# RWKV time mixing: values and u of a head on opposite partition halves, so that state and output products run over 128 rows

## The chip, the cores and the metric

The kernel runs on one core of one Trainium2 chip. The metric is the device time of one execution in microseconds (us). The core has a matrix engine (TensorE; PE for its products, PEld for its weight loads), VectorE (DVE), ScalarE (ACT), GpSimd (POOL) and a queue that issues DMAs (SP). TensorE reads its operands from SBUF and writes only to PSUM, whose 128 partitions hold 8 banks of 512 float32 values.

## The reference, cut to what matters

A hybrid block (attention, SSD, RG-LRU) is followed by two decoder layers. Each layer mixes 256 tokens in three branches (retention, RWKV-7, short convolution), merges them and ends with a mixture of 32 experts. What the change touches is the recurrence of RWKV-7, with 8 heads of 64 dimensions:

```python
def time_step(state, inp):
    rt, wt, ktt, vt, kht, at = inp
    sk = jnp.einsum('bhvk,bhk->bhv', state, kht)
    state = (state * wt[:, :, None, :]
             - sk[..., None] * (at * kht)[:, :, None, :]
             + vt[..., None] * ktt[:, :, None, :])
    return state, jnp.einsum('bhvk,bhk->bhv', state, rt)
```

## The kernel before

The kernel runs this recurrence in 4 chunks of 64 tokens (`NC`, `CHUNK`). A tile that holds heads has 128 partitions and an index j of 0 to 3; the lower 64 partitions are head 2j and the upper 64 head 2j + 1 (`HALVES`). Within a chunk the keys are rescaled by their decays into `kap` (from k) and `bet` (from a times kappa-hat), and the queries into `ar` (q = 0: alpha, q = 1: rho). `rwkv_inputs` (L1758) makes them, and turns the values to token rows in `v_tok`. `rwkv_chunks` (L1929) then does, per layer:

- m = alpha times beta for all chunks (L1958); "grams" of beta (rho only) and kappa (alpha and rho) against the queries (L1974), which DVE masks into `gram` (`mask`, L2128); `kap` and `bet` turned to token rows (`turn`, L1363), which ACT copies into `kb_tok`.
- the inverse of a unit triangular 64 by 64 matrix of each head and chunk: blocks of 16 on DVE (L2137 to L2191, with `mask(0)` to `mask(3)` in between), then two levels by products (L2005, L2015, L2021), ACT storing `z` and DVE `inv`.
- the chain over chunks c = 0 to 3: the right-hand side x (L2041, and from c = 1 the state's part L2043), u = inverse times x (L2052), stored negated by DVE (L2206); the next state s (L2059 values, from c = 1 L2061 the old state by an identity, L2062 u), scaled by DVE into `s0` (L2211), which the next chunk's x waits for; the outputs y (L2066 values, from c = 1 L2068 state, L2069 u), copied by ACT.

A float32 product is two PE instructions, each with its own weight load. Each product of the recurrence uses 64 rows and 64 columns of the array: a head whose operands lie on the lower half of the partitions writes to the lower half of PSUM. Loops alternate the two halves (`n ^ b`, `q ^ b`), so that consecutive products lie on opposite corners of the array.

While one of these products waits for another engine, TensorE works ahead on projections of later columns (`y.fill`, L1415, 128 rows by 128 columns of weights, 256 columns of tokens): `FILLS` gives 44 instructions in "base", and 4, 4 and 2 after the x, u and y products of each chunk. The count of this work is fixed; what is not done in a fill is done behind the recurrence. SP's queue loads weights (L1479) and late pieces of another matrix (L1659) as places come free; the loads behind the recurrence wait for products of TensorE, and the late pieces from the third on wait for the last y.

Every layer ends with the experts (L2827, 128 rows by 32 columns), whose weights stream in by DMA.

Of the kernel before, what the change touches and what calls it, by code (L numbers as in the profile page):

```python
# [11 lines left out]
ALU = mybir.AluOpType  # L12
# [3 lines left out]
P = 128  # L16
# [30 lines left out]
N_M = MW // P  # L47
# [10 lines left out]
CHUNK = 64  # L58
# [1303 lines left out]
def turn(nc, k, out, src, half, by="ident_64"):  # L1362
    return nc.tensor.matmul(out, src, k.const(by)[half, :], start=True, stop=True)  # L1363
# [394 lines left out]
def rwkv_inputs(k, y, block):  # L1758
# [103 lines left out]
    def _(dve):  # L1862
# [41 lines left out]
        for j in range(N_M):  # L1904
# [19 lines left out]
        dve.wait_ge(sem.v_turned, past.v_turned + 1)  # L1924
        nc.vector.tensor_copy(k.v_tok[:, :, :, :].rearrange("p (b c) j d -> p b (c j d)", b=2), k.ps[:, 6:8, :]
                              ).then_inc(sem.v_ready, 1)


def rwkv_chunks(k, y, block):  # L1929


    nc, sem, past = k.nc, y.sem, y.past
    ar, kap, bet, v_tok, gram, m, inv, z = k.ar, k.kap, k.bet, k.v_tok, k.gram, k.m, k.inv, k.z
    block_m, x, u, s0, kb_tok = k.block_m, k.x_rhs, k.u, k.s0, k.kb_tok
    all16 = lambda t: t.rearrange("p c j s -> p (c j) s")
# [14 lines left out]
    def _(pe):  # L1950
# [11 lines left out]
        for c in range(NC):  # L1962
            if c == 1:
                pe.wait_ge(sem.v_ready, past.v_ready + 1)
            if c == NC - 1:
                pe.wait_ge(sem.m_stored, past.m_stored + 1)
            t = times(c)
            for n in range(2):
                for j in range(N_M):
                    for b, src in enumerate((bet, kap)):  # L1970
                        h = HALVES[n ^ b]
                        out = k.ps[h, gram_bank[c] + b, j * P:(j + 1) * P].rearrange("p (q t) -> p q t", q=2)
                        q = slice(1 - b, 2)
                        ins = nc.tensor.matmul(out[:, q, :], src[h, j, t], ar[h, j, q, t], start=True, stop=True)  # L1974
            ins.then_inc(sem.gram_done, 1)

        pe.wait_ge(sem.gram_masked, past.gram_masked + 2)
        for n in range(2):
            for c in range(2):
                for j in range(N_M):  # L1980
                    for b, src in enumerate((kap, bet)):
                        h = HALVES[n ^ b]
                        ins = turn(nc, k, k.ps[h, 2 + b, spot(c * N_M + j)], src[h, j, times(c)], h)
            for j in range(N_M):
                for b, src in enumerate((kap, bet)):
                    h = HALVES[n ^ b]
                    ins = turn(nc, k, k.ps[h, 6 + b, spot(j)], src[h, j, times(2)], h)
        ins.then_inc(sem.kb_turned, 1)
# [42 lines left out]

        own = [(HALVES[q ^ b], b, i, 2 * b + i) for q in range(2) for i in range(2) for b in range(2)]
        for c in range(NC):
# [3 lines left out]
            else:  # L2037
                pe.wait_ge(sem.z_stored, past.z_stored + 2 * len(LEVELS))
            for h, b, i, j in own:
                out = k.ps[h, 2 + b, spot(i)]  # L2040
                ins = nc.tensor.matmul(out, gram[h, c, 1, j, 0, :], v_tok[h, c, j, :], start=True, stop=c == 0)  # L2041
                if c:
                    ins = nc.tensor.matmul(out, ar[h, j, 0, t], s0[h, c, j, :], start=False, stop=True)  # L2043
# [5 lines left out]
            else:  # L2049
                pe.wait_ge(sem.level_done, past.level_done + 2 * len(LEVELS))  # L2050
            for h, b, i, j in own:
                ins = nc.tensor.matmul(k.ps[h, 4 + b, spot(i)], inv[h, 1, c, j, :], x[h, j, :], start=True, stop=True)  # L2052
            ins.then_inc(sem.u_done, 1)
            y.fill(pe, f"solved{c}")
            pe.wait_ge(sem.u_stored, past.u_stored + c + 1)
            if c < NC - 1:
                for h, b, i, j in own:
# [6 lines left out]
            for h, b, i, j in own:  # L2064
# [54 lines left out]
    def _(dve):  # L2119
# [3 lines left out]
        def mask(c):  # L2123
            dve.wait_ge(sem.gram_done, past.gram_done + c + 1)
            for b in range(2):
                q = slice(1 - b, 2)
                masks = k.const("kap_masks").rearrange("p (o q c) -> p o q c", o=1, q=2).broadcast_to([P, N_M, 2, CHUNK])
                ins = nc.vector.tensor_tensor(gram[:, c, b, :, q, :],  # L2128
                                              k.ps[:, gram_bank[c] + b, :].rearrange("p (j q t) -> p j q t", j=N_M, q=2)[:, :, q, :],
                                              masks[:, :, q, :], ALU.mult)  # L2130
            ins.then_inc(sem.gram_masked, 1)
# [892 lines left out]
def memory_map(k):  # L3024
# [4 lines left out]
    def at(name, kb, shape, dt=F32):  # L3029
        return k.nc.alloc_sbuf_tensor_at(name, [P, *shape], dt, offset=base + int(kb * 1024))  # L3030
# [4 lines left out]
    k.kap, k.bet = at("kappa", 36, [N_M, S]), at("beta", 40, [N_M, S])  # L3035
    k.v_tok = at("rwkv_v", 44, [NC, N_M, CHUNK])
    k.chunk_ends = at("chunk_ends", 119, [NC - 1, N_M])
# [8 lines left out]
    k.z, k.block_m = at("z_inv", 76, [NC, N_M, CHUNK]), at("level_blocks", 80, [2, NC, N_M, CHUNK])  # L3046
    k.x_rhs, k.u = at("x_rhs", 88, [N_M, CHUNK]), at("u_neg", 89, [NC, N_M, CHUNK])
    k.base_diag, k.base_turned = at("base_diagonal", 119.25, [BASE, 2 * BASE]), at("base_turned", 121.25, [BASE, 2 * BASE])
    k.base_neg, k.base_inv = at("base_negated", 89, [BASE, BASE]), at("base_inverse", 90, [BASE, BASE])
    k.base_products, k.base_half = at("base_products", 91, [512]), at("base_half", 88, [64])  # L3050
    k.base_out, k.base_back = at("base_out", 76, [2, BASE, 2 * BASE]), at("base_back", 93, [2, BASE, 2 * BASE])
# [244 lines left out]
```

## Time and profile before

| | |
|---|---|
| median of 3 runs | 1906.79 us (1905.43 to 1912.23) |
| the profiled execution, its own time | 1912.72 us |
| its span, first to last instruction | 1910.9 us |
| busy in the span | PE 84%, PEld 57%, DVE 29%, ACT 16%, POOL 1% |
| DMA | 586.85 MB, mean 307 GB/s |
| mean granted TensorE clock | 0.917 of full speed |

A group in the trace is named by line, engine and operation, with out<-in tiles. For PE, `64*64 64x64` is rows * columns of the array and then the moving operand, partitions x elements. Times are from the span's start. RWKV's recurrence lies at 336 to 403 us in the first layer and at 1151 to 1216 us in the second.

### The profile page before, as it was taken

What the parts mean: (1) busy time and instruction counts of PE and PEld (TensorE: products, weight loads), DVE (VectorE), ACT (ScalarE), POOL (GpSimd) and SP (SyncE); (2) the same over time, 40 slices, a digit from 0 to 9 for tenths busy, and PEclk for the clock granted to TensorE, in tenths of its full rate; (3) what the DMA queues carried; (4) which work ended last, traced back from release to release, by engine and by line L of the source; (5) the groups of instructions that cost most, each with busy time, mean ns of one, the idle gap of its engine ahead of it and who ended that gap; (6) DMA issues with size and microseconds to landing.
All of it is one profiled execution on the core that took longest, in us unless ns stands there. A gap on an engine that the chain in (4) does not pass through costs nothing.

```text
span 1910.9 us, 24021 instructions
## 1 busy us (share of the span) xinstructions
PE 1611.3 (84%) x10672; PEld 1081.4 (57%) x10672; DVE 550.0 (29%) x1101; ACT 312.8 (16%) x615; POOL 19.1 (1%) x26
## 2 busy tenths in 40 slices
PE   8999999999999976666567798999999866666676
PEld 7786878878888832222122387788887322221222
DVE  6786755556311210100000255311112100000001
ACT  2433314122101110000000242221011000000001
POOL 0010000100000000000000001000000000000000
PEclk9999999999999998878787899999998988787888
DMA  8797743158586499999999941234864999999996
GB/s 321 265 356 272 286 149 127 45 209 319 198 341 269 173 425 434 430 429 433 430 431 430 401 157 46 91 131 176 349 266 162 427 429 435 429 431 432 430 429 289
DMA packets 89108, 586.85 MB, mean 307 GB/s; under 512 B 10223, under 2 KB 13225, under 8 KB 67753
## 3 DMA queue, kind: packets, MB, share of 16 engines
q1 hardware_dynamic: 87952, 581.21, 75.2%
q10 hardware_dynamic: 1049, 4.06, 0.6%
q8 instruction: 87, 1.43, 0.3%
q14 instruction: 20, 0.16, 0.0%
HBM read 584.17 MB, written 1.08 MB: 306 GB/s over the span
## 4 chain that ended last, share of the span: by engine, by line
PE 49%; DMA 32%; DVE 3%; issue 1%; ACT 1%; SPq 0%; ACTq 0%; DVEq 0%
DMA expert_halves<-in_w_exp_down 31%; PE ps L1415 11%; PE ps L2827 9%; PE ps L2407 9%; PE ps L2422 4%; PE ps L2452 3%; PE ps L2850 3%; PE ps L1418 1%; DMA late_ada<-in_w_ada 1%; PE ps L2806 1%; PE ps L1406 1%; PE ps L2005 0%; PE ps L2015 0%; DVE gram L2128 0%; DVE base_products L2173 0%
## 5 line engine op out<-in xcount | busy, mean ns | idle before, releaser
L2827 PE MATMUL ps<-expert_halves,gathered 128*32 128x512 f32 x2048 | 316.5, 773 | 191.2 <-DMA expert_halves<-in_w_exp_up 115.5
L2827 PEld LDWEIGHTS ps<-expert_halves,gathered 128*32 128x32 f32 x2048 | 78.3, 136 | 415.2 <-issue 200.1
L1415 PE MATMUL ps<-h,ring 128*128 128x256 f32 x1152 | 261.0, 383 | 0.0
L1415 PEld LDWEIGHTS ps<-h,ring 128*128 128x128 f32 x1152 | 215.8, 190 | 35.3 <-issue 4.4
L2999 DVE TENSOR_TENSOR gate_up_rows<-gate_up_rows,ps 128x512 f32<-128x512 f32 x16 | 11.0, 688 | 723.3 <-PE ps L2827 723.3
L2827 PE MATMUL ps<-expert_halves,gate_up_turned 128*32 128x512 f32 x1008 | 142.6, 715 | 72.2 <-DMA expert_halves<-in_w_exp_down 64.4
L2407 PE MATMUL ps<-h,ring 128*128 128x256 f32 x768 | 166.8, 379 | 0.0
L2407 PEld LDWEIGHTS ps<-h,ring 128*128 128x128 f32 x768 | 145.8, 190 | 20.2 <-issue 0.4
L294 PE MATMUL ps<-u,ring 128*128 128x256 f32 x640 | 143.5, 381 | 0.0
L294 PEld LDWEIGHTS ps<-u,ring 128*128 128x128 f32 x640 | 120.1, 190 | 19.3 <-issue 3.7
L2827 PEld LDWEIGHTS ps<-expert_halves,gate_up_turned 128*32 128x32 f32 x1008 | 33.9, 128 | 169.3 <-issue 79.9
L2422 PE MATMUL ps<-y_branches,ring 128*128 128x256 f32 x384 | 83.9, 379 | 0.0
L2422 PEld LDWEIGHTS ps<-y_branches,ring 128*128 128x128 f32 x384 | 73.0, 190 | 9.9
L2935 ACT ACTIVATE gathered<-ps,row_mod 128x128 f32<-128x128 f32 x64 | 24.1, 457 | 315.8 <-PE ps L2806 315.8
L351 DVE SCALAR_TENSOR_TENSOR ada_sum<-ada_ring,c_silu,ada_sum 128x1024 f32<-128x1024 f32 x56 | 73.9, 1320 | 4.0 <-DMA ada_ring<-in_w_ada 2.2
L2806 PEld LDWEIGHTS ps<-pick,h_tok 128*128 128x128 f32 x512 | 59.6, 194 | 17.9 <-issue 17.9
L2806 PE MATMUL ps<-pick,h_tok 128*128 128x128 f32 x512 | 63.9, 282 | 0.3 <-DVE pick L2756 0.2
L2850 PE MATMUL ps<-scatter,lora 128*128 128x256 f32 x256 | 59.9, 386 | 0.7 <-ACT lora L2969 0.7
L2452 PE MATMUL ps<-merged,ring 128*128 128x256 f32 x256 | 59.5, 384 | 0.0
L2850 PEld LDWEIGHTS ps<-scatter,lora 128*128 128x128 f32 x256 | 47.2, 190 | 21.4 <-issue 14.1
L1101 PE MATMUL ps<-mix,ring 128*128 128x256 f32 x256 | 56.7, 381 | 0.0
L2480 ACT ACTIVATE gates<-ps,layer_cols 128x256 f32<-128x256 f32 x48 | 22.8, 475 | 198.7 <-PE ps L2407 198.7
(500 smaller groups left out, 1505.9 us busy)
## 6 DMA issues: line engine op xcount, KB each, us to landing
expert_halves<-in_w_exp_gate SPq DMA_DIRECT2D x30, 4096.0 KB, 43.0
expert_halves<-in_w_exp_up SPq DMA_DIRECT2D x30, 4096.0 KB, 43.3
expert_halves<-in_w_exp_down SPq DMA_DIRECT2D x24, 4096.0 KB, 44.2
ring<-in_w_in SPq DMA_DIRECT2D x31, 2048.0 KB, 9.0
ada_ring<-in_w_ada SPq DMA_DIRECT2D x32, 1024.0 KB, 7.4
ring<-in_w_gate SPq DMA_DIRECT2D x12, 2048.0 KB, 8.3
expert_halves<-in_w_exp_down SPq DMA_DIRECT2D x10, 2048.0 KB, 10.0
late_ada<-in_w_ada SPq DMA_DIRECT2D x16, 1024.0 KB, 10.8
```

Source lines behind the costliest of these rows:

```text
L294: ins = nc.tensor.matmul(k.ps[0:w, t % 2, 0:S], slab[:, j, c:c + w], k.u_in[:, j, :], start=j == 0, stop=j == ND - 1)
L351: ins = nc.vector.scalar_tensor_tensor(acc, w, c, acc, ALU.mult, ALU.add)
L1101: ins = nc.tensor.matmul(k.ps[:, 3 + j // 2, j % 2 * S:(j % 2 + 1) * S], slab[:, m, j * P:(j + 1) * P], mix[:, 4 * OUT_ROWS[n] + m, :], st ...
L1415: ins = nc.tensor.matmul(k.ps[:, IN_BANK[t], 0:S], slab[:, j, c:c + w], k.h[:, j, :], start=j == 0, stop=j == ND - 1)
L2407: ins = nc.tensor.matmul(k.ps[:, t % 4, 0:S], slab[:, i, j % 4 * P:(j % 4 + 1) * P], k.h[:, i, :], start=i == 0, stop=i == ND - 1)
L2422: ins = nc.tensor.matmul(k.ps[:, 4 + t % 4, 0:S], slab[:, i, j * P:(j + 1) * P], k.y[:, BRANCHES[n], i, :], start=i == 0, stop=i == N_M - 1)
L2452: ins = nc.tensor.matmul(k.ps[:, j % 2, 0:S], slab[:, i, j % 4 * P:(j % 4 + 1) * P], merged[:, i, :], start=i == 0, stop=i == ND - 1)
L2480: nc.scalar.activation(gates[:, j, :], k.ps[:, t % 4, 0:S], ACT.Sigmoid, bias=cols["b_gate"][:, b:b + 1]).then_inc(sem.gate_stored, 1)
L2806: ins = nc.tensor.matmul(k.ps[:, bank, j % 4 * P:(j % 4 + 1) * P], h2_tok[:, t, j, :], picks[:, q % 2, t, :], start=t == 0, stop=t == NT - 1)
L2827: ins = nc.tensor.matmul(k.ps[r, bank, :], left[:, at + j, r], rows[:, i, :], start=begin and at + j == 0, stop=end == at + j)
L2850: ins = nc.tensor.matmul(k.ps[:, 4 + j // 2, j % 2 * S:(j % 2 + 1) * S], y_rows[:, j, :], scatter[:, q % 2, :], start=q == 0 and j % 2 == ...
L2935: ins = nc.scalar.activation(rows[:, q % 2, j, :], k.ps[:, 3, j % 4 * P:(j % 4 + 1) * P], ACT.Identity, bias=shift[:, j:j + 1], scale=gain ...
```

## The change

The values and u of a head share a tile now, `vu[n]` with n the head's half: values on the head's own half of the partitions, u on the other. The grams and the token-row keys of kappa go to the head's own half as well, and those of beta to the other, in one PSUM bank and one tile for each n. So the two products (values, u) that added up into a state or an output become one product with 128 rows and 64 columns. The old state's parts (the identity for s, rho for y) stay products of 64 rows and 64 columns. For this, the loops over grams and turns stay on one half n of the rows for 8 (turns: 12) products and alternate the columns; u's product writes to the opposite half of PSUM; the masks cover both q for beta's gram too; the copies of v and of u into `vu` are two DVE instructions of 64 partitions each instead of one of 128. Three small tiles of the base inverse move in SBUF.

```diff
         dve.wait_ge(sem.v_turned, past.v_turned + 1)
-        nc.vector.tensor_copy(k.v_tok[:, :, :, :].rearrange("p (b c) j d -> p b (c j d)", b=2), k.ps[:, 6:8, :]
-                              ).then_inc(sem.v_ready, 1)
+        for n, h in enumerate(HALVES):
+            ins = nc.vector.tensor_copy(k.vu[n][h, :, :, :].rearrange("p (b c) j d -> p b (c j d)", b=2), k.ps[h, 6:8, :])
+        ins.then_inc(sem.v_ready, 1)
...
                     for b, src in enumerate((bet, kap)):
-                        h = HALVES[n ^ b]
-                        out = k.ps[h, gram_bank[c] + b, j * P:(j + 1) * P].rearrange("p (q t) -> p q t", q=2)
+                        h = HALVES[n]
+                        out = k.ps[HALVES[n ^ 1 ^ b], gram_bank[c] + n, j * P:(j + 1) * P].rearrange("p (q t) -> p q t", q=2)
...
                     for b, src in enumerate((kap, bet)):
-                        h = HALVES[n ^ b]
-                        ins = turn(nc, k, k.ps[h, 2 + b, spot(c * N_M + j)], src[h, j, times(c)], h)
+                        h = HALVES[n]
+                        ins = turn(nc, k, k.ps[HALVES[n ^ b], 2 + n, spot(c * N_M + j)], src[h, j, times(c)], h)
...
-        own = [(HALVES[q ^ b], b, i, 2 * b + i) for q in range(2) for i in range(2) for b in range(2)]
+        own = [(q ^ b, HALVES[q ^ b], b, i, 2 * b + i) for q in range(2) for i in range(2) for b in range(2)]
...
-                ins = nc.tensor.matmul(k.ps[h, 4 + b, spot(i)], inv[h, 1, c, j, :], x[h, j, :], start=True, stop=True)
+                ins = nc.tensor.matmul(k.ps[HALVES[1 - n], 4 + b, spot(i)], inv[h, 1, c, j, :], x[h, j, :], start=True, stop=True)
...
-                    nc.tensor.matmul(out, kb_tok[h, 0, c, j, :], v_tok[h, c, j, :], start=True, stop=False)
+                    ins = nc.tensor.matmul(out, kb_tok[:, n, c, j, :], vu[n][:, c, j, :], start=True, stop=c == 0)
                     if c:
-                        nc.tensor.matmul(out, k.const("ident_64")[h, :], s0[h, c, j, :], start=False, stop=False)
-                    ins = nc.tensor.matmul(out, kb_tok[h, 1, c, j, :], u[h, c, j, :], start=False, stop=True)
+                        ins = nc.tensor.matmul(out, k.const("ident_64")[h, :], s0[h, c, j, :], start=False, stop=True)
...
-                nc.tensor.matmul(out, v_tok[h, c, j, :], gram[h, c, 1, j, 1, :], start=True, stop=False)
+                ins = nc.tensor.matmul(out, vu[n][:, c, j, :], gram[:, c, n, j, 1, :], start=True, stop=c == 0)
                 if c:
-                    nc.tensor.matmul(out, s0[h, c, j, :], ar[h, j, 1, t], start=False, stop=False)
-                ins = nc.tensor.matmul(out, u[h, c, j, :], gram[h, c, 0, j, 1, :], start=False, stop=True)
+                    ins = nc.tensor.matmul(out, s0[h, c, j, :], ar[h, j, 1, t], start=False, stop=True)
...
-            for b in range(2):
-                q = slice(1 - b, 2)
-                masks = k.const("kap_masks").rearrange("p (o q c) -> p o q c", o=1, q=2).broadcast_to([P, N_M, 2, CHUNK])
-                ins = nc.vector.tensor_tensor(gram[:, c, b, :, q, :],
...
+            masks = k.const("kap_masks").rearrange("p (o c) -> p o c", o=1).broadcast_to([P, N_M, 2 * CHUNK])
+            for n in range(2):
+                ins = nc.vector.tensor_tensor(gram[:, c, n, :, :, :].rearrange("p j q t -> p j (q t)"),
...
-            nc.vector.tensor_scalar(u[:, c, :, :].rearrange("p (b i) d -> p b (i d)", b=2), k.ps[:, 4:6, 0:2 * CHUNK],
-                                    -1.0, None, ALU.mult).then_inc(sem.u_stored, 1)
+            for n, h in enumerate(reversed(HALVES)):
+                ins = nc.vector.tensor_scalar(vu[n][h, c, :, :].rearrange("p (b i) d -> p b (i d)", b=2), k.ps[h, 4:6, 0:2 * CHUNK],
+                                              -1.0, None, ALU.mult)
+            ins.then_inc(sem.u_stored, 1)
```

## Rows read from the trace of the kernel before

**Rows 1.** The page's chain that ended last, shares of the span by line:
```profile
DMA expert_halves<-in_w_exp_down 31%; PE ps L1415 11%; PE ps L2827 9%; PE ps L2407 9%; PE ps L2422 4%; PE ps L2452 3%; PE ps L2850 3%; PE ps L1418 1%; DMA late_ada<-in_w_ada 1%; PE ps L2806 1%; PE ps L1406 1%; PE ps L2005 0%; PE ps L2015 0%; DVE gram L2128 0%; DVE base_products L2173 0%
```

**Rows 2.** The same chain in order of time (start, us, what), first layer's recurrence:
```profile
345.61 0.90 DVE gram L2128 x2
...
376.83 1.06 PE ps L1415 x4
```

**Rows 3.** The chain in order of time, behind the first layer's recurrence:
```profile
463.09 0.38 SPq L1479
...
463.51 11.02 DMA late_ada<-in_w_ada
```

**Rows 4.** Timeline (start, us to the last end), chunk 0 of the first layer:
```profile
374.52 0.63 PE L2041 MATMUL ps<-rwkv_v,gram 64*64 64x64 f32 x16
...
376.15 0.68 PE L2052 MATMUL ps<-x_rhs,inverse 64*64 64x64 f32 x16
...
376.76 1.13 PE L1415 MATMUL ps<-h,ring 128*128 128x256 f32 x4
...
377.82 0.34 PE L2059 MATMUL ps<-rwkv_v,kb_tok 64*64 64x64 f32 x4
...
380.04 0.70 PE L1415 MATMUL ps<-h,ring 128*128 128x256 f32 x2
```

**Rows 5.** Timeline of PE, ends of the s and y products, chunks 1 and 3:
```profile
384.58 0.33 PE L2059 MATMUL ps<-rwkv_v,kb_tok 64*64 64x64 f32 x2
...
388.20 0.48 PE L1415 MATMUL ps<-h,ring 128*128 128x256 f32 x1
...
400.91 0.33 PE L2066 MATMUL ps<-gram,rwkv_v 64*64 64x64 f32 x2
...
402.79 0.48 PE L1415 MATMUL ps<-h,ring 128*128 128x256 f32 x1
```

**Rows 6.** Timeline of PE where only the rows of the array change:
```profile
296.66 1.24 PE L1415 MATMUL ps<-h,ring 128*128 128x256 f32 x5
297.83 2.00 PE L1777 MATMUL ps<-p_rwkv,lora 64*128 64x256 f32 x16
299.76 3.72 PE L1415 MATMUL ps<-h,ring 128*128 128x256 f32 x16
...
239.58 0.87 PE L1038 MATMUL ps<-constants,layer_rows 126*128 126x126 f32 x4
```

**Rows 7.** The forms in that last group, by line and shape, 239 to 241 us:
```profile
L1038 PE MATMUL ps<-constants,layer_rows 24*128 24x24 f32 x2 | 0.5, 238 | 0.0
```

**Rows 8.** Timeline of PE, 128 rows on alternating column halves, first block:
```profile
40.99 1.10 PE L608 MATMUL ps<-row_params,constants 128*64 128x1 f32 x32
```

**Rows 9.** DVE's groups by shape, 334 to 403 us (busy us, mean ns, idle before):
```profile
L2128 DVE TENSOR_TENSOR gram<-ps,constants 128x512 f32<-128x512 f32 x4 | 2.7, 680 | 0.0
L2137 DVE TENSOR_SCALAR base_diagonal<-m_target,constants 128x512 f32<-128x512 f32 x1 | 2.7, 2691 | 1.7 <-ACT m_target L2076 1.7
...
L2206 DVE TENSOR_SCALAR u_neg<-ps 128x256 f32<-128x256 f32 x4 | 1.7, 425 | 15.3 <-PE ps L2052 15.3
L2128 DVE TENSOR_TENSOR gram<-ps,constants 128x256 f32<-128x256 f32 x4 | 1.6, 410 | 0.0
...
L1925 DVE COPY rwkv_v<-ps 128x1024 f32<-128x1024 f32 x1 | 1.2, 1225 | 1.0 <-PE ps L1363 1.0
```

**Rows 10.** Timeline of DVE and POOL at the start of the base inverse:
```profile
339.09 4.88 POOL L2115 TENSOR_TENSOR level_blocks<-m_target,constants 128x1024 f32<-128x1024 f32 x2 [8.18 <-ACT m_target L2076]
...
342.61 1.92 DVE L2140 SCALAR_TENSOR_TENSOR base_diagonal<-m_target,constants,base_diagonal 128x512 f32<-128x512 f32 x1
```

**Rows 11.** Windows (length, busy by engine, PEclk, DMA), levels in both layers:
```profile
361.00:375.00 14.00, 13.81 (x344) 12.62 (x344) 3.39 (x4) 2.82 (x6) 0.00 (x0) 0.88 0.01 4
...
1176.00:1188.00 12.00, 11.99 (x336) 11.10 (x338) 3.13 (x3) 2.77 (x5) 0.00 (x0) 1.00 0.02 4
```

**Rows 12.** Timeline of PE, the first product behind the base inverse:
```profile
361.19 0.30 PE L2005 MATMUL ps<-inverse,level_blocks 64*64 64x64 f32 x3 [1.91 <-ACT inverse L1946]
```

More of the change, by code:

```diff
@@ L1981, in _ @@
                     for b, src in enumerate((kap, bet)):
-                        h = HALVES[n ^ b]
-                        ins = turn(nc, k, k.ps[h, 2 + b, spot(c * N_M + j)], src[h, j, times(c)], h)
+                        h = HALVES[n]
+                        ins = turn(nc, k, k.ps[HALVES[n ^ b], 2 + n, spot(c * N_M + j)], src[h, j, times(c)], h)
             for j in range(N_M):
                 for b, src in enumerate((kap, bet)):
-                    h = HALVES[n ^ b]
-                    ins = turn(nc, k, k.ps[h, 6 + b, spot(j)], src[h, j, times(2)], h)
+                    h = HALVES[n]
+                    ins = turn(nc, k, k.ps[HALVES[n ^ b], 6 + n, spot(j)], src[h, j, times(2)], h)
         ins.then_inc(sem.kb_turned, 1)
@@ L2038, in _ @@
                 pe.wait_ge(sem.z_stored, past.z_stored + 2 * len(LEVELS))
-            for h, b, i, j in own:
+            for n, h, b, i, j in own:
                 out = k.ps[h, 2 + b, spot(i)]
-                ins = nc.tensor.matmul(out, gram[h, c, 1, j, 0, :], v_tok[h, c, j, :], start=True, stop=c == 0)
+                ins = nc.tensor.matmul(out, gram[h, c, n, j, 0, :], vu[n][h, c, j, :], start=True, stop=c == 0)
                 if c:
@@ L2050, in _ @@
                 pe.wait_ge(sem.level_done, past.level_done + 2 * len(LEVELS))
-            for h, b, i, j in own:
-                ins = nc.tensor.matmul(k.ps[h, 4 + b, spot(i)], inv[h, 1, c, j, :], x[h, j, :], start=True, stop=True)
+            for n, h, b, i, j in own:
+                ins = nc.tensor.matmul(k.ps[HALVES[1 - n], 4 + b, spot(i)], inv[h, 1, c, j, :], x[h, j, :], start=True, stop=True)
             ins.then_inc(sem.u_done, 1)
@@ L2056, in _ @@
             if c < NC - 1:
-                for h, b, i, j in own:
+                for n, h, b, i, j in own:
                     out = k.ps[h, 6 + b, spot(i)]
-                    nc.tensor.matmul(out, kb_tok[h, 0, c, j, :], v_tok[h, c, j, :], start=True, stop=False)
+                    ins = nc.tensor.matmul(out, kb_tok[:, n, c, j, :], vu[n][:, c, j, :], start=True, stop=c == 0)
                     if c:
-                        nc.tensor.matmul(out, k.const("ident_64")[h, :], s0[h, c, j, :], start=False, stop=False)
-                    ins = nc.tensor.matmul(out, kb_tok[h, 1, c, j, :], u[h, c, j, :], start=False, stop=True)
+                        ins = nc.tensor.matmul(out, k.const("ident_64")[h, :], s0[h, c, j, :], start=False, stop=True)
                 ins.then_inc(sem.s_done, 1)
-            for h, b, i, j in own:
+            for n, h, b, i, j in own:
                 out = k.ps[h, 4 + b, spot(i)]
-                nc.tensor.matmul(out, v_tok[h, c, j, :], gram[h, c, 1, j, 1, :], start=True, stop=False)
+                ins = nc.tensor.matmul(out, vu[n][:, c, j, :], gram[:, c, n, j, 1, :], start=True, stop=c == 0)
                 if c:
-                    nc.tensor.matmul(out, s0[h, c, j, :], ar[h, j, 1, t], start=False, stop=False)
-                ins = nc.tensor.matmul(out, u[h, c, j, :], gram[h, c, 0, j, 1, :], start=False, stop=True)
+                    ins = nc.tensor.matmul(out, s0[h, c, j, :], ar[h, j, 1, t], start=False, stop=True)
             ins.then_inc(sem.y_done, 1)
@@ L2124, in mask @@
             dve.wait_ge(sem.gram_done, past.gram_done + c + 1)
[L2125 to L2130 removed]
+            masks = k.const("kap_masks").rearrange("p (o c) -> p o c", o=1).broadcast_to([P, N_M, 2 * CHUNK])
+            for n in range(2):
+                ins = nc.vector.tensor_tensor(gram[:, c, n, :, :, :].rearrange("p j q t -> p j (q t)"),
+                                              k.ps[:, gram_bank[c] + n, :].rearrange("p (j x) -> p j x", j=N_M), masks, ALU.mult)
             ins.then_inc(sem.gram_masked, 1)
@@ L3035, in memory_map @@
     k.kap, k.bet = at("kappa", 36, [N_M, S]), at("beta", 40, [N_M, S])
-    k.v_tok = at("rwkv_v", 44, [NC, N_M, CHUNK])
+    k.vu = [at(f"rwkv_v_u{n}", kb, [NC, N_M, CHUNK]) for n, kb in enumerate((44, 89))]
     k.chunk_ends = at("chunk_ends", 119, [NC - 1, N_M])
```

10 lines of the change are left out of this document (5 added, 5 removed).

## The prediction

> **What bounds the kernel now.** The page's chain comes first: outside the expert stages it consists of TensorE's lines, with VectorE in the base inverse [rows 1]. The chain in order of time then says who sets the end inside the recurrence. From 339 to 361 us it is DVE: the masks L2128 themselves stand in the chain [rows 2], while TensorE works off its 44 fills and then stands idle for 1.91 us [rows 12]. From 361 us on it is TensorE: even the fills L1415 between the chunk's products stand in the chain [rows 2]. So in the chunk loop no other engine's wait ends last; as the fills are a fixed amount of work, each microsecond that the s and y products gain or lose moves everything behind them. Nothing later takes this up: the weight load behind the recurrence is issued when TensorE's products free its place (SP's L1479), the late piece comes right behind it in the same queue [rows 3], and the experts' streams start behind these. The same order runs in both layers.
>
> Then the timeline of one chunk, for prices. The reader is to see start-to-start times, not durations, since products overlap.
>
> - On equal shapes, two opposite 64 by 64 corners run at the same time: L2041's 16 instructions take 0.63, of which the last one's own duration is 0.218, so 0.41/15 = 0.028 each, a pair in 0.058 with rounding [rows 4].
> - At a change of shape two things come on top. First a gap: the last of L2052 starts at 376.15 + 0.68 - 0.218 = 376.61, L1415 at 376.76, that is 0.148 later instead of 0.055 [rows 4]. The other way, L1415's last start is 376.76 + 1.13 - 0.379 = 377.51 and L2059 starts at 377.82: 0.309 instead of L1415's usual 0.216 [rows 4]. Both give 0.093. Second, the first load is no longer hidden: L2052 behind a change takes 0.68 for the same 16 that L2041 without one does in 0.63 [rows 4], so the second instruction of a tile comes 0.107 after the first, not 0.058.
>
> **Is that so when only the rows change?** The change puts products of 128 rows by 64 columns (values with u) and of 64 by 64 (old state) in turn. No row before shows this very pair. The nearest one changes the rows alone, 128*128 to 64*128: L1415's last start is 296.66 + 1.24 - 0.379 = 297.52, L1777 starts at 297.83, again 0.31; and back, 297.83 + 2.00 - 0.389 = 299.44 to 299.76, about 0.31 [rows 6]. And four instructions that alternate between 126 and 24 rows on the same 128 columns [rows 7] take 0.87, so (0.87 - 0.237)/3 = 0.21 each [rows 6], though 24 columns alone would stream in a fraction of that. So I take 0.093 and the exposed load for each change. The Trainium skill, "TensorEngine Tiling (Array Packing)", section Tiling Modes, lists 128x64 and 64x64 as different modes and says that changing the mode, not just the tile, drains TensorE; by this rule the sum stands as below, while if only the tile counted, the rival "free" would hold.
>
> **The s and y products.** From c = 1, each of the 8 heads has a wide product (two instructions) and a narrow one (two instructions), in this order. One head then costs 0.107 (wide to wide) + 0.148 (to narrow) + 0.107 + 0.148 (to the next wide) = 0.51 us, with both column halves in one queue, since each change lets nothing run beside it. A part of 8 heads is 4.08 us.
>
> - Chunk 0 has no old state: s and y are 32 instructions of one shape, in pairs on both column halves. That such pairs on the same rows overlap, loads too, L608 shows: 32 in 1.10, so 0.029 each [rows 8]. 0.107 + 14 x 0.058 + 0.148 = 1.07, against 380.04 - 377.82 = 2.22 now [rows 4]: -1.15.
> - Chunk 1: two parts, 8.16, against 388.20 - 384.58 = 3.62 now [rows 5]: +4.54. Chunk 2 repeats it: +4.54.
> - Chunk 3 has y alone: 4.08 against 402.79 - 400.91 = 1.88 [rows 5]: +2.20.
>
> That is +10.13 per layer, +20.3 for both. Per part the instructions fall from 48 to 32; the saving is real but 16 changes of shape come with it, 80 per layer. The bounds: with no price a head takes 4 instructions in 0.116, a part 0.93; with the gap but no exposed load 0.412, a part 3.30.
>
> **The masks.** Beta's mask grows from 256 to 512 elements: 680 - 410 = 0.27 us, four times per layer [rows 9]. They stand in the chain. But the first lies ahead of L2140, which takes 1.92 us and ends at 344.53 because POOL's products end only at 343.97 [rows 10]; I count that it would end there anyway. So 3 x 0.27 x 2 = +1.6 (bounds 0 and 2.2).
>
> **Edits costed at nothing.** The second copy of v adds at most 1.23 (its elements per partition stay as they are), in DVE's idle 1.7 ahead of L2137 [rows 9]; uncovered it would be +2.5 in all. Queued behind it are L2137 and, on TensorE, the second chunk's grams. The second store of u adds at most 0.43 [rows 9], four times per layer; behind it stand s and y on TensorE, and TensorE meanwhile does its four fills, 1.06 us [rows 2]; uncovered, with all 8 exposed, +3.4. Grams and turns now keep to one half of the rows for a while and alternate columns; by L608 they keep their pace, and 1.91 us of idle behind the fills cover a loss [rows 12]. Its rows are 128 and not 64, so this is a rival below. u's product crosses to the opposite half: still two separate corners, no cost. SBUF places, no cost.
>
> **The granted clock.** In the first layer it was 0.88 over 361 to 375 us, in the second 1.00 over the like stretch [rows 11]: behind the idle time of 1.91 us the lower level (1.2 GHz) was granted for 0.24 x 14 = 3.4 us, which loses 1.7. The masks lengthen that idle to about 2.7. The second layer may lose as much, or the first nothing: +/-1.7, centre 0.
>
> **Sum.** 20.3 + 1.6 = +21.9. The profiled execution took 1912.72 (span 1910.9 and 1.8 around it), 5.9 above the median; from it 1934.6 would come, and from the median of 1906.79, which I forecast against, **1928.7**.
>
> **The rivals.**
>
> *Free: a change of rows alone costs nothing while the column half stays.* Then a part takes 0.93 and chunk 0 the same 1.07; chunks 1 and 2 cost 1.86 + 0.14 = 2.00 and chunk 3 1.07: 6.14 against 11.34, -5.2 per layer. -10.4 + 1.6 = -8.8, so **1898**. For it: instruction counts, and no row with these two shapes in turn. Against it: all changes in the rows cost 0.093, also those of rows alone [rows 6]. It decides from a price below 4.4/80 = 0.055 us per change on; at 0.093 the change has lost.
>
> *Cheaper: the gap is paid, the load stays hidden* since the weights go to the same column half. A part 3.30, +6.2 per layer, +14.0 in all: **1921**. Against it: the exposed 0.05 behind each change that I looked at [rows 4].
>
> *Rows serialise: products that share rows do not overlap.* Each of the 224 instructions of grams and turns takes 0.058 instead of 0.029, 64 of them twice that: +8.4 per layer, less 1.91 + 0.81 of idle; chunk 0 another 0.93: +6.6 per layer on top, **1942**. Against it: L608's pace [rows 8]. The Trainium skill, "TensorE: Matmul & The Clock Gate", Part 3, says that a weight load overlaps with running products only when the row group differs. L608's loads share all rows and come at 0.029, so here the trace disagrees.
>
> *The lower clock is granted in the s and y parts.* Of a head's 0.51, 4 x 0.058 = 0.23 is streaming; at half speed it doubles: 45% of 20.4 us per layer, +18 on top, **1947**, more if the gaps double too. For it: the clock did fall at this place once [rows 11]. Against: that was behind idle time, and these parts leave none.
>
> **Chances.** The forecast 0.75 (its own range 1924 to 1935), cheaper 0.08, free 0.08, rows serialise 0.05, clock 0.04. Leaving out the last three is 0.17, so the range is 1918 (cheaper, masks at 0, clock +1.7 better) to 1940 (the forecast with masks at 2.2, both clocks, u's stores and part of the grams exposed). 0.5% is 9.5 us, about what this kernel's measurement can tell from no change: "free" lies at -8.8, half on each side of that bound. Faster 0.04, same 0.05, slower 0.91.
>
> **What would show it.** Right: in chunks 1 and 2 the stretch from the first s product to the next fill takes about 8.2 us instead of 3.6, with starts 0.148 apart at each change between 128*64 and 64*64; chunk 0's stretch falls to about 1.1; masks all near 0.68; L1415 behind u starts no later. Wrong: starts of 0.029 to 0.06 across these changes (free); 0.058 between wide and wide behind a change (cheaper); grams that end past the masks' turn (rows serialise); a granted clock below 1.00 between 377 and 425 us. It would also fail if less than the whole shift arrived behind the recurrence, to be seen in the interval from its last y product to the end.

## The result and the profile after

The changed kernel takes 1945.03 us (median; 1942.58 to 1948.02) against 1908.16 us for the kernel before, timed beside it: ratio 1.0194, 95% interval 1.0173 to 1.0215, so 36.9 us slower. The forecast was 1928.7 with a range of 1918 to 1940: the sign is right, the size is 16 us short and outside the range. The profiled execution took 1948.02 (span 1946.2, granted clock 0.91 on average).

In the page's chain that ended last, the recurrence has two new members, the y products L2066 and L2068, with 1% of the span each; the experts' loads stand in it under three names now, with 32% together where it was one with 31% [compare rows 1]:

```profile
DMA expert_halves<-in_w_exp_down 18%; PE ps L1415 12%; DMA expert_halves<-in_w_exp_up 10%; PE ps L2406 9%; PE ps L2826 8%; DMA expert_halves<-in_w_exp_gate 4%; PE ps L2421 4%; PE ps L2451 3%; PE ps L2849 1%; PE ps L1418 1%; PE ps L2805 1%; PE ps L2066 1%; PE ps L2068 1%; PE ps L1406 1%; DMA late_ada<-in_w_ada 1%
```

Where the time went is read fastest from DVE's stores of u, one or two per chunk, since everything in the chunk loop lies between two of them. First DVE's timeline of the kernel before (chunks 1 and 2 of the first layer), then that of the changed one (chunks 0 to 3 of the first layer, 1 and 2 of the second):

```profile
383.65 0.42 DVE L2206 TENSOR_SCALAR u_neg<-ps 128x256 f32<-128x256 f32 x1 [4.12 <-PE ps L2052]
...
391.81 0.42 DVE L2206 TENSOR_SCALAR u_neg<-ps 128x256 f32<-128x256 f32 x1 [4.81 <-PE ps L2052]
```

```profile
373.85 0.86 DVE L2204 TENSOR_SCALAR rwkv_v_u<-ps 64x256 f32<-64x256 f32 x2 [1.52 <-PE ps L2053]
...
379.45 0.86 DVE L2204 TENSOR_SCALAR rwkv_v_u<-ps 64x256 f32<-64x256 f32 x2 [3.52 <-PE ps L2053]
...
396.16 0.86 DVE L2204 TENSOR_SCALAR rwkv_v_u<-ps 64x256 f32<-64x256 f32 x2 [11.03 <-PE ps L2053]
...
412.94 0.86 DVE L2204 TENSOR_SCALAR rwkv_v_u<-ps 64x256 f32<-64x256 f32 x2 [11.20 <-PE ps L2053]
...
1214.97 0.86 DVE L2204 TENSOR_SCALAR rwkv_v_u<-ps 64x256 f32<-64x256 f32 x2 [3.52 <-PE ps L2053]
...
1231.84 0.86 DVE L2204 TENSOR_SCALAR rwkv_v_u<-ps 64x256 f32<-64x256 f32 x2 [11.30 <-PE ps L2053]
```

Chunk 1 takes 396.16 - 379.45 = 16.71 us from u to u instead of 8.16; the forecast was 8.16 + 4.54 = 12.70 (8.16 is here the time from u to u before, not the two parts of 4.08). The four us on top of it show up in the timeline of PE, which has two paces for the same pattern, here in the s products and then in the y products of chunk 1:

```profile
380.39 0.33 PE L2060 MATMUL ps<-rwkv_v_u,kb_tok 128*64 128x64 f32 x2
380.64 0.33 PE L2062 MATMUL ps<-states,constants 64*64 64x64 f32 x2
380.90 0.33 PE L2060 MATMUL ps<-rwkv_v_u,kb_tok 128*64 128x64 f32 x2
...
386.22 0.47 PE L2066 MATMUL ps<-gram,rwkv_v_u 128*64 128x64 f32 x2
386.62 0.47 PE L2068 MATMUL ps<-alpha_rho,states 64*64 64x64 f32 x2
387.03 0.47 PE L2066 MATMUL ps<-gram,rwkv_v_u 128*64 128x64 f32 x2
```

In the s products a head takes 380.90 - 380.39 = 0.51 us, as worked out. In the y products it takes 387.03 - 386.22 = 0.81. The windows over the chunk loop say why (length, busy by engine, granted clock, DMA), first of both layers of the kernel before and then of the changed one:

```profile
379.00:400.00 21.00, 21.00 (x398) 17.48 (x395) 2.15 (x6) 3.26 (x11) 0.00 (x0) 1.00 0.54 202
1190.00:1214.00 24.00, 24.00 (x438) 19.87 (x434) 2.97 (x7) 3.26 (x11) 0.00 (x0) 1.00 0.26 89
```

```profile
379.00:394.50 15.50, 15.50 (x117) 11.27 (x114) 1.27 (x3) 0.61 (x3) 0.00 (x0) 0.67 0.72 272
396.00:411.00 15.00, 15.00 (x107) 10.87 (x104) 1.27 (x3) 1.01 (x4) 0.00 (x0) 0.68 0.01 1
...
1212.00:1232.00 20.00, 20.00 (x176) 14.80 (x176) 1.43 (x4) 1.60 (x5) 0.00 (x0) 0.74 0.31 106
```

A clock of 0.67 over 15.5 us is the lower level (1.2 GHz) for two thirds of it, while PE has no idle time at all: busy 15.50 of 15.50. Before, it was 1.00 in the chunk loops of both layers. Added up over both layers' recurrences, from the values' turn to the product behind the last chunk, the change cost 19.2 + 20.0 = 39.2 us in the profiled execution. About 4 us less pass in the rest of the span, which the change does not touch; already ahead of its first edit the changed kernel's execution is 2.4 us ahead (the values' turn starts at 331.6 instead of 334.0).

### The profile page after: what moved, and what is told of

Read it like the earlier page. It is cut to its first block, busy times and chain, and to the rows that moved or that the text cites. A ratio compares the mean times of both kernels' runs of the same rounds, so it can differ in the third digit from the quotient of the medians.

```text
span 1946.2 us, 23583 instructions
## 1 busy us (share of the span) xinstructions
PE 1638.4 (84%) x10448; PEld 1096.6 (56%) x10448; DVE 556.7 (29%) x1111; ACT 312.7 (16%) x615; POOL 19.3 (1%) x26
## 3 DMA queue, kind: packets, MB, share of 16 engines
HBM read 584.17 MB, written 1.08 MB: 301 GB/s over the span
## 4 chain that ended last, share of the span: by engine, by line
PE 49%; DMA 33%; DVE 2%; ACT 1%; issue 1%; SPq 0%; ACTq 0%; DVEq 0%
DMA expert_halves<-in_w_exp_down 18%; PE ps L1415 12%; DMA expert_halves<-in_w_exp_up 10%; PE ps L2406 9%; PE ps L2826 8%; DMA expert_halves<-in_w_exp_gate 4%; PE ps L2421 4%; PE ps L2451 3%; PE ps L2849 1%; PE ps L1418 1%; PE ps L2805 1%; PE ps L2066 1%; PE ps L2068 1%; PE ps L1406 1%; DMA late_ada<-in_w_ada 1%
## 5 line engine op out<-in xcount | busy, mean ns | idle before, releaser
L1415 PE MATMUL ps<-h,ring 128*128 128x256 f32 x1152 | 268.8, 390 | 0.1
L1415 PEld LDWEIGHTS ps<-h,ring 128*128 128x128 f32 x1152 | 220.8, 195 | 37.4 <-issue 4.4
L2406 PE MATMUL ps<-h,ring 128*128 128x256 f32 x768 | 166.8, 379 | 0.0
L2406 PEld LDWEIGHTS ps<-h,ring 128*128 128x128 f32 x768 | 145.8, 190 | 20.2 <-issue 0.4
```

The source lines that it names most:

```text
L1415: ins = nc.tensor.matmul(k.ps[:, IN_BANK[t], 0:S], slab[:, j, c:c + w], k.h[:, j, :], start=j == 0, stop=j == ND - 1)
L2406: ins = nc.tensor.matmul(k.ps[:, t % 4, 0:S], slab[:, i, j % 4 * P:(j % 4 + 1) * P], k.h[:, i, :], start=i == 0, stop=i == ND - 1)
```

## The experiments

Two theories stood against each other at first. *Gaps* (theory A in the expectations below): the changes of shape cost what the prediction said, and the clock is a second cost, which comes with this pattern. *Wide products* (theory B): the 128-row products are slow by themselves, or by what the merging made of the layout, and the changes of shape are not the point. Each run was timed beside the kernel before:

| run | what it does | median us | ratio to before, 95% | u to u, chunks 1 and 2 |
|---|---|---|---|---|
| changed kernel | | 1945.03 | 1.0173 to 1.0215 | 16.7 to 16.9 |
| grouped | all wide products, then all narrow | 1902.48 | 0.9958 to 0.9985 | 7.00 |
| one shape | narrow ones padded to 128 rows | 1900.66 | 0.9939 to 0.9972 | 6.77 |
| y grouped | only y's products grouped | 1913.54 | 1.0009 to 1.0034 | 9.88, once 12.67 |
| fills between | fills between s and y | 1947.10 | 1.0172 to 1.0214 | 14.7 to 17.7 |
| changes alone | kernel before with changes of shape | 1935.34 | 1.0109 to 1.0159 | 13.44 |
| beside | a second narrow product beside each | 1931.36 | 1.0112 to 1.0154 | 12.86 |
| busy | one shape, and work behind the grams | 1899.97 | 0.9932 to 0.9968 | 6.77 |
| late mask | busy, and the last mask moved | 1896.36 | 0.9917 to 0.9949 | 6.77 |

**Grouped.** The same products in another order: eight heads' wide products, then eight heads' narrow ones, so that a part has two changes of shape and not sixteen.

```diff
-                    if c:
-                        ins = nc.tensor.matmul(out, k.const("ident_64")[h, :], s0[h, c, j, :], start=False, stop=True)
+                for n, h, b, i, j in own if c else ():
+                    out = k.ps[h, 6 + b, spot(i)]
+                    ins = nc.tensor.matmul(out, k.const("ident_64")[h, :], s0[h, c, j, :], start=False, stop=True, skip_group_check=True)
```

The y products likewise; `start` is set for the first product of a bank alone.

> The changed kernel, but in each chunk all 8 wide products (128 rows by 64 columns) come first and then all 8 narrow ones (64 by 64), for s and for y; the work is the same. Theory A (each change of shape costs a gap of 0.093 us and an exposed load, and behind these sparse stretches the lower clock is granted): 4 stretches of 16 instructions at 0.107 + 6 x 0.058 + 0.148 = 0.60 us, so s and y of chunks 1 and 2 take 2.4 us instead of 3.6 in the kernel before and 10.5 in the changed one; from one u product to the next 7.0 us; granted clock 1.00 there; about 1902 us, below the kernel before. Theory B (products over 128 rows, or grams and turns on one half of the rows, are themselves what is slow and what lets the clock fall, in whatever order): the stretch stays above 7 us and the time above 1935.

Measured 1902.48, 42 us less than the changed kernel with the same instructions. The timeline of PE in chunk 1 (wide s, narrow s, wide y):

```profile
385.38 0.69 PE L2060 MATMUL ps<-rwkv_v_u,kb_tok 128*64 128x64 f32 x16
385.99 0.68 PE L2063 MATMUL ps<-states,constants 64*64 64x64 f32 x16
386.60 0.69 PE L2067 MATMUL ps<-gram,rwkv_v_u 128*64 128x64 f32 x16
```

Sixteen wide instructions take 385.99 - 385.38 = 0.61 us up to the first narrow one, as sixteen of 64 by 64 do [rows 4]; *wide products* falls. Here, too, a wide and a narrow product add up in one place of PSUM, so the third theory of the next expectation, that this is what costs, falls with it.

**One shape.** The old state lies in two tiles padded with zeros on the other half (POOL clears them, DVE stores the state in two halves), and the narrow products take all 128 rows; the padding changes no sum. There is no change of shape left inside s and y.

```diff
-                        ins = nc.tensor.matmul(out, k.const("ident_64")[h, :], s0[h, c, j, :], start=False, stop=True)
+                        ins = nc.tensor.matmul(out, k.const("ident_64")[:, :], s0[n][:, c, j, :], start=False, stop=True)
...
-                    ins = nc.tensor.matmul(out, s0[h, c, j, :], ar[h, j, 1, t], start=False, stop=True)
+                    ins = nc.tensor.matmul(out, s0[n][:, c, j, :], ar[:, j, 1, t], start=False, stop=True)
```

> The changed kernel with no change of shape inside s and y: each head of a pair has a state tile of its own, zero on the other head's half, so that the old state's products run over 128 rows too; order of the products as in the changed kernel; DVE stores the state in two halves. Theory A: 64 instructions in pairs, 0.107 + 30 x 0.058 + 0.148 = 2.0 us for s and y of a middle chunk, 6.6 us from one u product to the next, clock 1.00, about 1900 us. Theory B: more wide products than in the changed kernel, so 1945 us or more. A third theory C, that the cost lies in the accumulation of a wide and a narrow product into one place of PSUM: it would also be gone here, but not in the run with the products grouped, which accumulates the same.

Measured 1900.66. DVE's stores of u are 389.75 - 382.98 = 6.77 apart:

```profile
382.98 0.86 DVE L2211 TENSOR_SCALAR rwkv_v_u<-ps 64x256 f32<-64x256 f32 x2 [3.10 <-PE ps L2055]
...
389.75 0.86 DVE L2211 TENSOR_SCALAR rwkv_v_u<-ps 64x256 f32<-64x256 f32 x2 [3.68 <-PE ps L2055]
```

**y grouped.** Half of the cure, to see whether the price per change scales. Only y's products are grouped, as above.

> The changed kernel with only y's products grouped (wide first, then narrow); s keeps a change of shape at each product. Theory A: s takes 4.1 us at the full clock as in the changed kernel, y 1.2 us; from u to u 9.8 us and about 1913 us if the clock stays at 1.00, up to 13 us and 1925 if the lower clock is still granted behind s. The difference between the two is the clock's part by itself. Theory B: from u to u above 14 us, 1940 or more.

Measured 1913.54, with 9.88 us from u to u at a full clock. The profiled execution took 1919.30, the longest of ten, and its second layer shows the lower clock even here, in one chunk; one trace cannot say how often it comes (windows; the first is from the first layer):

```profile
379.00:394.50 15.50, 15.50 (x207) 11.62 (x203) 2.54 (x6) 2.42 (x8) 0.00 (x0) 1.00 0.71 271
...
1210.00:1226.00 16.00, 16.00 (x167) 11.99 (x162) 2.11 (x5) 1.60 (x5) 0.00 (x0) 0.79 0.00 1
```

**Fills between.** Can the clock be kept by large products? The changed kernel, with eight fill instructions between s and y in chunks 1 and 2. The eight are taken from the fixed amount that would otherwise follow behind the recurrence.

```diff
-                  + [(f"{_w}{_c}", _s) for _c in range(NC) for _w, _s in (("rhs", 2), ("solved", 2), ("state", 1))]
+                  + [(f"{_w}{_c}", _s) for _c in range(NC) for _w, _s in (("rhs", 2), ("solved", 2), ("mid", 4 * (0 < _c < NC - 1)), ("state", 1))]
...
+                y.fill(pe, f"mid{c}")
```

> The changed kernel with 8 instructions of the later projections (128 by 128, 1.7 us, taken from work that comes behind the recurrence) between the s and the y products of chunks 1 and 2; all changes of shape stay. If the lower clock comes from s and y standing back to back: clock 1.00 or nearly, s and y 4.1 us each, 14.6 us from u to u with the fills, about 1930 us. If the clock falls all the same: 16 to 17 us for the products alone and 1945 us. Theory A leaves both open for the clock's part (the difference is its price); it says that the 4.1 us of each part stay.

The time did not fall: 1947.10. Windows of the first layer, the turns and fills ahead of the levels and then chunks 1 and 2:

```profile
347.00:358.00 11.00, 10.62 (x110) 9.40 (x111) 10.55 (x38) 1.51 (x2) 0.00 (x0) 0.53 0.01 1
379.00:394.50 15.50, 15.50 (x157) 11.46 (x157) 2.54 (x6) 1.21 (x4) 0.00 (x0) 1.00 0.65 243
396.00:411.00 15.00, 15.00 (x113) 10.93 (x112) 1.27 (x3) 1.60 (x5) 0.00 (x0) 0.79 0.01 3
```

The clock fell later in the chunk loop, but it fell. From u to u were 17.65, 17.58, 17.62 and 14.68 us; the last had the full clock throughout, so the lower one still costs 2.9 us in each of three chunks, where in the changed kernel it was 3.8 to 4.0 in each of four (16.7 to 16.9 against 12.87 in the run beside, below). From the u product of chunk 0 to the product behind chunk 3 both layers take 97.8 us together, with 6.9 us of fills moved in, against 97.5 in the changed kernel, so some 6.6 us are saved there. Of these, 3.8 were lost ahead of the levels, where this edit changes nothing: the clock was 0.53 there, and 0.54 in the second layer, and the levels start 2.3 and 1.5 us later behind the store of m. The rest does not show in the time, where the intervals leave some 6 us open.

**Changes alone.** The price of the changes by itself. This run is the kernel before, with nothing merged; only the old state's products in s and y get 128 rows (padded with zeros as above), so that a head has 64, 128 and 64 rows in turn.

```diff
-                        nc.tensor.matmul(out, k.const("ident_64")[h, :], s0[h, c, j, :], start=False, stop=False)
+                        nc.tensor.matmul(out, k.const("ident_64")[:, :], s0[n][:, c, j, :], start=False, stop=False)
...
-                    nc.tensor.matmul(out, s0[h, c, j, :], ar[h, j, 1, t], start=False, stop=False)
+                    nc.tensor.matmul(out, s0[n][:, c, j, :], ar[:, j, 1, t], start=False, stop=False)
```

> The kernel before, in which nothing is merged (values and u stay products of 64 rows, grams, turns and masks as before), but the old state's products in s and y run over 128 rows, with the state of the other head as zeros, so that the shape changes twice per head. Work and count of instructions are those of the kernel before. Theory A (the changes of shape and the clock that falls behind them are the loss): per head 0.148 + 0.107 + 0.148 + 0.12 = 0.52 us, a part 4.2 instead of 1.8, five parts per layer: +24 at the full clock, 1932 us, and about 1949 if the lower clock is granted as in the changed kernel. Theory B (the loss comes with the merged products or with the new layout of grams and turns): about 1908 us.

Measured 1935.34, 27 us above the kernel before. The timeline (one head) and the window of that stretch:

```profile
385.44 0.33 PE L2063 MATMUL ps<-states,constants 128*64 128x64 f32 x2
385.70 0.27 PE L2064 MATMUL ps<-u_neg,kb_tok 64*64 64x64 f32 x1
...
385.96 0.33 PE L2063 MATMUL ps<-states,constants 128*64 128x64 f32 x2
```

```profile
379.00:394.50 15.50, 15.50 (x209) 11.87 (x205) 2.11 (x5) 1.52 (x6) 0.00 (x0) 1.00 0.68 261
```

A head takes 385.96 - 385.44 = 0.52, as in the changed kernel, but the clock is 1.00 in the chunk loops of both layers. So the changes of shape need no merged products to cost this, and gaps of this length do not by themselves bring the lower clock.

**Beside.** This left the question of what the clock costs by itself. The run above has six instructions in a head's 0.52 us, the changed kernel four in 0.51. So here the changed kernel gets a second narrow product in the opposite corner of the array; nobody reads its result.

```diff
                         ins = nc.tensor.matmul(out, k.const("ident_64")[h, :], s0[h, c, j, :], start=False, stop=True)
+                        ins = nc.tensor.matmul(k.ps[HALVES[1 - n], 6 + b, spot(2 + i)], k.const("ident_64")[HALVES[1 - n], :],
+                                               s0[HALVES[1 - n], c, j, :], start=True, stop=True)
```

The y products likewise.

> The changed kernel, with a second 64x64 product behind each narrow one, in the opposite corner of the array (the rows of old state that the narrow one leaves free); its result goes to a part of the PSUM bank that nobody reads. The changes of shape and the path through the head stay those of the changed kernel: two per head, 0.15 us each. What differs is that a head issues six instructions in its 0.51 us, as in the run of the changes alone, instead of four. If the lower clock in the s and y parts comes with the merged products doing less beside the same gaps, it stays away here: the granted clock is 1.00 in these parts, a head 0.52 us, from u product to u product 12.9 us in chunks 1 and 2, and the time 1929 us (estimate: 1945 less about 16 that the lower clock takes in the chunk loops of both layers). If the lower clock has nothing to do with what is issued beside the gaps, but with the two row groups or with the order of the parts, it is granted as before: u to u 16.7 us, time 1946. Whichever it is, the difference of this run to the changed kernel is the price of the clock by itself.

Measured 1931.36, 13.7 us less than the changed kernel, with half as many instructions again in these parts (48 instead of 32 each). One head in the timeline, and windows of both layers:

```profile
385.31 0.33 PE L2068 MATMUL ps<-gram,rwkv_v_u 128*64 128x64 f32 x2
385.57 0.27 PE L2070 MATMUL ps<-alpha_rho,states 64*64 64x64 f32 x1
385.57 0.27 PE L2071 MATMUL ps<-alpha_rho,states 64*64 64x64 f32 x1
...
385.83 0.33 PE L2068 MATMUL ps<-gram,rwkv_v_u 128*64 128x64 f32 x2
```

```profile
379.00:394.50 15.50, 15.50 (x183) 11.22 (x181) 2.11 (x5) 1.59 (x5) 0.00 (x0) 1.00 0.72 272
...
1212.00:1232.00 20.00, 20.00 (x245) 14.71 (x245) 2.11 (x5) 2.04 (x7) 0.00 (x0) 1.00 0.01 2
```

The two narrow products start together (385.57), so the path of a head is the same 0.52 us, and the clock is 1.00. Both runs' profiles give the clock's price in the chunk loop, from the u product of chunk 0 to the product behind chunk 3: 49.4 and 48.1 us in the changed kernel's two layers, 40.1 and 40.1 here, 17.3 together. The profiled executions were the longest of the changed kernel's four and the shortest of this run's. The medians give less, 13.7, and the ratios to the kernel before, 1.0194 and 1.0133, give 11.6; by their intervals, whose half width is 0.0021 each, some 6 us either way must be allowed.

**Busy, and late mask.** A smaller effect remained. At the full clock the last of the grams starts 4.4 to 5.2 us behind the end of ACT's store of m in the new layout (6.3 and 6.6 in the kernel before), and the turns, which wait for the second mask, still start at 7.8. Without other work there TensorE then idles 2.4 to 2.9 us instead of 0.7 and 1.0, and in all ten such stretches of the changed kernel and of the runs grouped, one shape, y grouped, fills between and beside the lower clock follows in the turns and fills. *Idle* (theory D): work in that hole keeps the clock. *Half* (its rival): the turns on one half of the rows bring it, whatever stands ahead. The run busy adds twelve products, which nobody reads, to the version with one shape, and late mask also moves the fourth mask behind the base inverse on DVE, so that only the levels wait for it.

```diff
+        pe.wait_ge(sem.gram_masked, past.gram_masked + 1)
+        keep_busy(k, pe, 2, 6)
...
-        pe.wait_ge(sem.gram_masked, past.gram_masked + NC)
+        pe.wait_ge(sem.gram_masked, past.gram_masked + NC - 1)
...
+            if n == 0 and g == 0:
+                pe.wait_ge(sem.gram_masked, past.gram_masked + NC)
...
-        mask(3)
...
+        mask(3)
```

> The kernel with one shape in s and y, and 12 instructions of 128 by 128 whose result nobody reads (2.6 us) between the grams and the turns, where TensorE otherwise waits for the second mask. Theory D (the grams end 1.7 us earlier than in the kernel before, so TensorE stands idle for 2.9 us instead of 0.9, and behind that idle the lower clock is granted during the turns and the fills): clock 1.00 up to the levels; the first product of the levels starts 23.0 us behind the store of m in both layers, as the masks alone make it (22.2 in the kernel before; 23.7 in the kernel with one shape and no such filling); about 1.5 us below that kernel, 1899. Rival (the clock falls because turns and grams stay on one half of the rows): clock 0.5 over part of the turns all the same, and 23.7 us.

> As the run before, and the mask of the last chunk stands behind the base inverse on VectorE instead of inside its chain (its banks are needed only by the levels' updates). If the masks stand on the path that sets the end here: the first product of the levels at 21.8 us behind the store of m, 1.2 us earlier per layer, about 1897 us. If another wait ends last there (TensorE's fills end at 20.5): less than that.

Busy: windows of the second layer, ahead of the levels, of the version with one shape and then with the twelve products:

```profile
1150.00:1186.00 36.00, 32.41 (x568) 28.60 (x570) 23.73 (x53) 7.60 (x12) 5.16 (x4) 0.91 0.01 3
```

```profile
1150.00:1186.00 36.00, 32.34 (x594) 28.56 (x596) 24.50 (x53) 7.71 (x12) 5.88 (x4) 1.00 0.01 4
```

The clock is 1.00 instead of 0.91, and the levels start 22.97 us behind the store of m instead of 23.72 (first layer: 23.04 instead of 23.74), which speaks for *idle*. The first layer tests it less well: there the grams themselves got the lower clock in part (0.80 on average) and were done later, so the hole was not there. In the total this does not show: 1899.97 against 1900.66.

Two other runs bear on *half*, too, though they were not made for it. In changes alone the turns alternate the halves as in the kernel before; in its second layer TensorE idled 1.81 us in front of them, and the lower clock came. In grouped the turns stay on one half; in its second layer, where the grams had the lower clock in part, TensorE idled 0.88 us, and the clock was 1.00 over the turns. The windows of these turns, in this order:

```profile
1172.00:1178.00 6.00, 4.66 (x97) 4.59 (x98) 5.83 (x28) 0.04 (x1) 0.00 (x0) 0.72 0.01 3
```

```profile
1158.50:1162.00 3.50, 2.84 (x96) 2.71 (x96) 3.46 (x8) 0.22 (x1) 0.00 (x0) 1.00 0.03 5
```

So turns on one half of the rows are neither needed for the fall nor enough for it.

Late mask takes the levels to 22.22 and 21.98 us, as early as in the kernel before (22.18). The timeline of PE, first the run busy and then late mask, shows how much of the wait for the base inverse is left in the first layer (in the second it is 2.13 and then 1.62 us):

```profile
362.42 1.15 PE L2008 MATMUL ps<-inverse,level_blocks 64*64 64x64 f32 x32 [0.86 <-ACT inverse L1947]
```

```profile
361.70 1.15 PE L2008 MATMUL ps<-inverse,level_blocks 64*64 64x64 f32 x32 [0.17 <-ACT inverse L1947]
```

With 1896.36 it has the lowest median, 0.67% below the kernel before (0.51% to 0.83%). Busy, at 0.50% below it, is not told apart from it by the intervals.

## Why the prediction was short

**The changes of shape: right.** The chain in order of time has both ends of this step, chunk 0 without an old state and the y products of chunk 1:

```profile
373.72 1.06 PE ps L1415 x4
374.79 0.66 PE ps L2060 x16
375.45 0.47 PE ps L2066 x16
375.91 0.63 PE ps L1415 x2
...
384.68 0.40 PE ps L2066 x2
385.08 0.40 PE ps L2068 x2
```

Chunk 0's s and y take 375.91 - 374.79 = 1.12 us in the chain and 1.08 from start to start in PE's timeline (forecast 1.07). With old state, a head takes 0.51 us at the full clock, as worked out; without the clock's fall, in the run beside, chunks 1 and 2 cost 12.87 - 8.16 = +4.7 (forecast +4.54), and the time is 1.33% above before, 25.4 us, against the forecast of 21.9. The Trainium skill, "TensorEngine Tiling (Array Packing)", section Tiling Modes, says that a change of the mode drains TensorE, and the trace agrees: 0.15 us from wide to narrow, where only the rows change, instead of the 0.055 without a change. Grouping the same instructions regains 42 us, the clock's part included. The rivals free and cheaper fall with that.

**The clock: the step that failed.** The prediction gave the lower clock in the s and y parts a chance of 0.04, and dismissed it because it had been seen "behind idle time, and these parts leave none". The fall that it went by [rows 11] lay in the levels, ahead of the chunk loop. The trace shows the lower clock in s and y without idle time (busy 15.50 of 15.50). The term "+/-1.7, centre 0" should have been about +12 to +17 (by the ratios, the medians and the profiles of the changed kernel and the run beside). The rival's own sum was good: +18, 1947 against 1945.03 measured. Its per-head term was a little small, 0.51 + 0.23 = 0.74 where 0.81 was measured, since the gaps stretch as well: 0.24 instead of 0.15 at each change. Against that, the fall covered only part of the loop (0.67 and 0.68 in the first layer, not 0.50), but slowed the fills and the x products inside it too.

What brings it is shown in part. Same pattern of changes, same path, a second product beside each narrow one: it stays away (beside, changes alone). All products grouped, or of one shape: it stays away in the chunk loop as well. Large products between the parts: it came later. Whether it is the number of instructions, of rows at work or of products side by side that counts was not taken apart.

**The masks: right.** DVE's groups by shape, masks and stores of u:

```profile
L2126 DVE TENSOR_TENSOR gram<-ps,constants 128x512 f32<-128x512 f32 x8 | 5.1, 679 | 0.0
L2204 DVE TENSOR_SCALAR rwkv_v_u<-ps 64x256 f32<-64x256 f32 x8 | 3.4, 422 | 27.3 <-PE ps L2053 27.3
```

A mask takes 679 ns on all eight halves, and in the first layer the levels start 23.00 us behind the store of m instead of 22.18: +0.82, three times 0.27. Late mask, which takes the whole fourth mask out of that chain (two halves of 679 ns), brings the levels back to 22.22. **The second stores: right, with no cover left.** The pair of stores of u of 422 ns each ends at 373.85 + 0.86 = 374.71, while the fills in the chain above run to 374.78 and the s products follow directly. The second copy of v also stays hidden; DVE's next instruction still waits 0.47 us for ACT, where it was 1.70 [the store of m; rows 9]:

```profile
336.65 2.69 DVE L2134 TENSOR_SCALAR base_diagonal<-m_target,constants 128x512 f32<-128x512 f32 x1 [0.47 <-ACT m_target L2075]
```

**Grams and turns: costed at nothing, and not quite.** *Rows serialise* is wrong in the other direction. In the midst of the grams PE's timeline has this, and the same again from 338.73 on:

```profile
338.23 0.27 PE L1975 MATMUL ps<-alpha_rho,kappa 64*64 64x128 f32 x1
338.23 0.27 PE L1975 MATMUL ps<-alpha_rho,beta 64*64 64x64 f32 x1
338.24 0.37 PE L1975 MATMUL ps<-alpha_rho,kappa 64*64 64x128 f32 x2
```

Of any three products of 64 rows two share a half of the rows, yet three start within 0.01 us, and so do their weight loads (three at 338.23 to 338.24 in PEld's timeline, 0.13 us each). The loads of [rows 8], all on the same 128 rows, show it best:

```profile
40.99 1.01 PEld L608 LDWEIGHTS ps<-row_params,constants 128*64 128x64 f32 x32
```

32 loads in 1.01 us start about 0.03 us apart, while each of L608's products takes 0.197 us. The Trainium skill's rule in "TensorE: Matmul & The Clock Gate", Part 3, that a load overlaps with running products only where the row group differs, is contradicted by both. But faster grams only lengthened the idle time in front of the turns, and the second layer lost 23.63 - 22.19 = 1.4 us where 0.8 was forecast: there the last turn started 12.30 us behind the store of m instead of 10.37, at the lower clock, and the last fill behind the turns 23.09 instead of 19.90.

**Nothing later takes it up: right.** The 39.2 us of the recurrences arrive at the end, within the 4 us by which other parts of the span differ.

## What to carry to other kernels

Count the changes of shape before the instructions: merging products took a third of the instructions out of s and y and cost 37 us, and the same merged products, ordered so that a shape comes eight heads at a time, were 42 us faster. Padding a product with zeros to its neighbour's shape did as well (1900.66 against 1902.48, which the intervals do not tell apart). When a change thins out TensorE's work without idle time, price the lower clock as a case of its own; one cannot read from "busy 100%" that the full clock stays.

## What the runs showed that was not expected

The granted clock fell in a stretch in which TensorE is recorded as busy throughout, and it did not fall when a product that nobody reads ran beside each narrow one: more work, 13.7 us less by the medians. It also fell in the turns and fills behind 2.4 to 2.9 us of idle time between grams and turns, and twelve products in that place brought the clock from 0.91 back to 1.00 in the second layer. At the lower level a change of shape took longer too, 0.24 us from start to start instead of 0.15.
